# A two-layer trunk on eight cores: the depthwise convolution with four taps of 32 channels stacked on the partitions, and the prompts' attention heads mixed with the other group's projections

## The chip, the cores and the metric

The kernel runs on the 8 cores of one Trainium2 chip, each core with its own share of the tokens and no exchange between cores. The metric is the device time in microseconds (us) of the slowest core.

## What is computed

Two trunk layers over 32 prompts of 256 tokens and 2 samples of 1024 tokens, model width 1024. Layer 0 has, behind one input projection, a depthwise convolution of 31 taps over 512 channels and a differential attention of 4 heads. The part of the reference that the change touches:

```python
def conformer_conv(u, conv_w, conv_b, ln_g, ln_b):
    a, gt = jnp.split(u, 2, axis=-1)
    z = a * jax.nn.sigmoid(gt)
    z = lax.conv_general_dilated(z, conv_w, window_strides=(1,), padding=[(15, 15)],
        feature_group_count=CONV_CH) + conv_b          # 31 taps, 512 channels
    return jax.nn.silu(layer_norm(z, ln_g, ln_b))
...
    o = diff_attention(q, k_all, v_all, lam)           # softmax 0 minus lam * softmax 1
    o = rms_norm(o, subln_g) * (1.0 - lam_init)
    mixed = jnp.concatenate([conv_out, o.reshape(B, S, DIFF_WIDTH)], axis=-1) @ w_out
```

After that come the norm, the residual, a SwiGLU FFN of hidden width 2816, and layer 1 (windowed attention and FFN).

## The kernel before

Each core has 1280 output tokens: four prompts (1024 tokens, groups g=0 and g=1 of 512 tokens, that is two prompts each) and 256 tokens of a sample, which layer 0 computes on 512 (group g=2). Activations lie with the channels on the 128 partitions and the tokens along the free axis. A Python planner writes one list of steps by hand (`mix0_samples`, `mix0_prompts`, `rest_of_layer`, ...); each engine's program walks that list in order and takes from each step what is its own, so the list sets the order on every engine. Side work (norms, statistics) is put between matmul groups by `Timed` lists with due times.

Layer 0 runs so: projections of the sample group; the sample's attention, 40 steps (8 units of head and half of the queries, 5 steps of 256 keys each); the prompts' `glu` projections (value times sigmoid, input of the convolution); the prompts' q, k and v projections (24 matmul groups of 8); the prompts' attention, 16 units of one step; then `out_group` (8 groups of 8 matmuls) for g=2, 0, 1 with the norms, and the FFN.

One attention step is `score0` (L1049, 4 matmuls of 64 partitions x 256 columns into a pair of banks), the exponential on ScalarE (L1301, 1024 elements), and `pv0` (L1065, 8 matmuls). The last step of a unit is followed by `diff_end`: VectorE combines the two softmaxes out of banks 4 and 5 (L1531 to L1547; there is only this pair, so the next unit's `pv0` waits for it), ScalarE takes the inverse root (L1315, L1317), and VectorE scales (L1552). `turn0` (L1076) transposes.

The convolution is done on TensorE: for each of 4 blocks of 128 channels, VectorE builds 31 diagonal matrices of 128x128 (`diag`, L1523), and each tap is one matmul with its diagonal:

```python
ins = e.matmul(banks[s.bk[0]][:, :], diag_t[:, s.j, :], zs_v[:, s.c, s.j:s.j + 512], start=s.j == 0, stop=s.j == 30)
```

L1101 is this line for the sample group (124 matmuls of 512 columns, 3 or 4 in each attention step); L1090 that for the prompts (16 x 31 matmuls of 256 columns, one batch of 31 in each attention unit). `convln` is the layer norm over the convolution's channels, with the final silu (L1353) on ScalarE.

Weights come in pieces of 1 MB (bf16) through a ring of 3 slots (`NWB`), issued by GpSimd in the order in which the planner asked for them; a piece's load waits until the piece three before it is used up. `mod_piece` is a piece of the adaLN weights, used by 32 matmuls of 2 columns (L946). The line of all dense matmul groups is also L946. SyncE (SP) issues the loads of tokens (L1666) and the stores of k and v (L1674, L1679), in the order of the list.

Of the kernel before, what the change touches and what calls it, by code (L numbers as in the profile page):

```python
# [8 lines left out]
F32 = mybir.dt.float32  # L9
# [15 lines left out]
DGRP = ((0, 8), (8, 16), (16, 24), (24, 31))  # L25
# [93 lines left out]
class Schedule:  # L119
    def __init__(self):  # L120
        self.steps = []
        self.uses = [0] * 8
        self.evac = [False] * 8
        self.rr = list(range(8))
        self.rri = 0
        self.count = {}
        self.pieces = []

# [121 lines left out]
    def kvcast(self, s):  # L250

        self.add(s.kind[0] + "cast", **{k: s[k] for k in ("dst", "c", "g", "tl", "N") if k in s})
# [85 lines left out]
    def rest_of_layer(self, l, order, ready, nxt):  # L338
# [4 lines left out]
        ws = [self.piece("w_out%d" % l, i) for i in range(2)]  # L343
        last = []
        chains = []
        for k, g in enumerate(order):
            if l == 1 and k == 2:
# [3 lines left out]
            for us in self.out_group(l, g, ws, o, b, k == 0, k == 2, last, 4 + k % 2 if l == 0 else (6, 6, 5)[k]):  # L351
                next(heads, None)
                us += 0.2 if l == 0 else 1.1
                for side in ready + chains:
                    side.advance(us)
            for r in ready:
                r.finish()
            ready = []
# [37 lines left out]
    def mix0_samples(self):  # L396
# [38 lines left out]
        for i in range(2):  # L435
            w = self.piece("w_in", i)
            for cc in range(2):
# [3 lines left out]
                self.add("zvalid", c=i * 2 + cc)  # L441
        self.mark("proj0s")
# [10 lines left out]
        cj = [0, 0]  # L453
        cbk = None

        def conv_some(n):
            nonlocal cbk
            for _ in range(n):
                if cj[0] == 4:
                    return  # L460
                if cj[1] == 0:
                    self.add("diag", c=cj[0], ver="s")
                    cbk = self.bank(7)
                self.add("conv_s", c=cj[0], j=cj[1], bk=cbk)
                cj[1] += 1
                if cj[1] == 31:
                    self.add("conv_s_end", c=cj[0], bk=cbk)
                    cj[0], cj[1] = cj[0] + 1, 0

        for i in range(-1, 40):  # L470
# [12 lines left out]
            conv_some(4 if k == 0 else 3)  # L483
# [8 lines left out]
            if k == 2 and len(late) == 2 and i > 11:  # L492
                self.turn0("s", h - 1 if qh == 0 else h, 0, [x[1] for x in late], None)
                late = []
        conv_some(124)
        made[3].finish()
        self.turn0("s", 3, 0, [x[1] for x in late], None)
        self.mark("att0s")

    def diff_end(self, who, u, bo):  # L500
        o = self.n("os")
        self.add("diff_end", who=who, u=u, bo=bo, o=o, dn=self.n("dn"), td=self.n("td"))
        return o
# [13 lines left out]
    def convln(self, who, g, hver, hfree, banks, t0=0.0):  # L517
# [1324 lines left out]
```

## Time and profile before

| | us |
|---|---|
| median of 3 runs (1393.38 to 1395.79) | 1395.43 |
| the profiled execution's own time | 1395.34 |
| its span on the slowest core (core 0) | 1393.8 |
| spans of the other cores | 1379.8 to 1392.7 |
| TensorE busy on core 0 | 1176.6 (84%) |
| DVE (VectorE) / ACT (ScalarE) busy | 515.6 / 557.7 |

In rows of the profile PE is TensorE's matmuls and PEld its weight loads, DVE is VectorE, ACT is ScalarE, POOL is GpSimd. "idle before <-X" is time in which the engine stood still, and X is what ended it. PEclk is TensorE's granted clock as a share of 2.4 GHz.

### The profile page before, as it was taken

What the parts mean: (1) busy time and instruction counts of PE and PEld (TensorE: products, weight loads), DVE (VectorE), ACT (ScalarE), POOL (GpSimd) and SP (SyncE); (2) the same over time, 40 slices, a digit from 0 to 9 for tenths busy, and PEclk for the clock granted to TensorE, in tenths of its full rate; (3) what the DMA queues carried; (4) which work ended last, traced back from release to release, by engine and by line L of the source; (5) the groups of instructions that cost most, each with busy time, mean ns of one, the idle gap of its engine ahead of it and who ended that gap; (6) DMA issues with size and microseconds to landing.
All of it is one profiled execution on the core that took longest, in us unless ns stands there. A gap on an engine that the chain in (4) does not pass through costs nothing.

```text
span 1393.8 us, 22126 instructions; the slowest of 8 cores (1379.8 to 1393.8 us)
## 1 busy us (share of the span) xinstructions
PE 1176.6 (84%) x7490; PEld 608.2 (44%) x7602; DVE 515.6 (37%) x1113; ACT 557.7 (40%) x908; POOL 57.3 (4%) x110
## 2 busy tenths in 40 slices
PE   0569587788988779999999999897786989999995
PEld 0224344345773324444444444444443455555542
DVE  0244265214664565121220017547356412221053
ACT  1343554433336875111112236665577511112231
POOL 0100000000000000000000000100000000000000
PEclk9989898899998999999999999999998999999998
DMA  8856415057320110563554767603103043323585
GB/s 161 138 128 124 119 32 91 0 90 183 63 50 12 30 32 1 91 116 74 114 98 87 144 111 127 119 28 70 32 1 61 1 91 61 61 52 63 105 141 156
DMA packets 29563, 113.53 MB, mean 81 GB/s; under 512 B 4752, under 2 KB 7568, under 8 KB 21392
## 3 DMA queue, kind: packets, MB, share of 16 engines
q0 software_dynamic: 16800, 90.26, 36.7%
q1 hardware_dynamic: 12656, 21.86, 4.9%
q8 instruction: 66, 1.08, 0.3%
q14 instruction: 41, 0.34, 0.1%
HBM read 190.82 MB, written 11.53 MB: 145 GB/s over the span
## 4 chain that ended last, share of the span: by engine, by line
PE 66%; DMA 11%; DVE 8%; ACT 8%; issue 7%; DVEq 0%; ACTq 0%; POOL 0%; SPq 0%; POOLq 0%
PE ps L946 41%; PE ps L988 13%; PE ps L1090 3%; PE ps L966 3%; DMA s_wb<-w_in 2%; DMA s_x<-xs 2%; DMA s_x<-xp 2%; DMA s_wb<-w_down 1%; PE ps L1065 1%; DVE s_td L1419 1%; DVE s_td L1437 1%; PE ps L1101 1%; DMA s_h<-xs 1%; ACT s_u L1242 1%; ACT s_sqr L1225 1%
## 5 line engine op out<-in xcount | busy, mean ns | idle before, releaser
L946 PE MATMUL ps<-s_u,s_wb 128*128 128x512 bf16 (+2 forms) x3149 | 670.6, 368 | 39.7 <-ACT s_u L1242 14.5
L946 PEld LDWEIGHTS ps<-s_u,s_wb 128*128 128x128 bf16 x3216 | 313.2, 100 | 370.2 <-issue 75.6
L988 PE MATMUL ps<-s_h,s_wb 128*128 128x512 bf16 (+1 forms) x1035 | 217.6, 363 | 6.9 <-DMA s_wb<-w_down 5.6
L1262 ACT ACTIVATE s_p<-ps 128x512 f32<-128x512 f32 (+2 forms) x148 | 81.3, 553 | 323.4 <-PE ps L946 323.3
L1449 DVE TENSOR_TENSOR s_h<-s_p,ps 128x512 bf16<-128x512 f32 (+1 forms) x132 | 84.9, 644 | 315.0 <-PE ps L946 301.3
L988 PEld LDWEIGHTS ps<-s_h,s_wb 128*128 128x128 bf16 x1056 | 102.9, 98 | 111.7 <-issue 9.6
L966 PE MATMUL ps<-s_sqr,s_ones 128*128 128x512 bf16 (+1 forms) x135 | 50.4, 395 | 70.4 <-ACT s_sqr L1225 70.2
L1301 ACT ACTIVATE s_p<-ps 128x1024 bf16<-128x1024 f32 x88 | 89.2, 1021 | 14.4 <-PE ps L1123 7.1
L1419 DVE SCALAR_TENSOR_TENSOR s_td<-s_x,s_mpar,s_rstd 128x512 f32<-128x512 f32 (+1 forms) x96 | 65.3, 724 | 26.0 <-ACT s_rstd L1234 25.6
L1242 ACT ACTIVATE s_u<-s_td,s_mpar 128x512 bf16<-128x512 f32 (+1 forms) x88 | 57.7, 698 | 29.3 <-DVE s_td L1419 28.4
L1441 DVE TENSOR_TENSOR s_x<-s_x,s_td 128x512 f32<-128x512 f32 (+1 forms) x96 | 62.2, 648 | 10.7 <-DVE s_td L1437 0.9
L1090 PE MATMUL ps<-s_h,s_diag 128*128 128x256 bf16 x496 | 59.2, 277 | 6.2 <-ACT s_h L1332 4.2
L1437 DVE SCALAR_TENSOR_TENSOR s_td<-s_h,s_mpar,s_rstd 128x512 f32<-128x512 f32 (+1 forms) x64 | 45.6, 713 | 42.3 <-ACT s_rstd L1234 42.3
L1254 ACT ACTIVATE s_h<-ps 128x512 f32<-128x512 f32 (+1 forms) x64 | 36.0, 562 | 57.1 <-PE ps L988 35.0
L1090 PEld LDWEIGHTS ps<-s_h,s_diag 128*128 128x128 bf16 x496 | 47.5, 99 | 17.2 <-issue 10.4
L1225 ACT ACTIVATE s_sqr<-s_h 128x512 bf16<-128x512 f32 (+1 forms) x84 | 49.0, 601 | 11.1 <-DMA s_h<-xs 7.6
L966 PEld LDWEIGHTS ps<-s_sqr,s_ones 128*128 128x128 bf16 x140 | 13.8, 99 | 89.9 <-issue 80.1
L1254 ACT ACTIVATE s_u<-ps 128x512 f32<-128x512 f32 (+1 forms) x28 | 15.0, 536 | 90.4 <-PE ps L988 86.2
L1397 DVE TENSOR_TENSOR s_mpar<-ps,s_const 128x8 f32<-128x8 f32 x24 | 3.9, 164 | 123.4 <-PE ps L946 122.7
L1225 ACT ACTIVATE s_diag<-s_x 128x512 bf16<-128x512 f32 (+1 forms) x72 | 42.0, 598 | 15.4 <-DVE s_x L1441 10.0
L1065 PE MATMUL ps<-s_h,s_p 128*128 128x129 bf16 x448 | 36.5, 227 | 10.0 <-DVE s_td L1541 8.4
L1437 DVE SCALAR_TENSOR_TENSOR s_td<-s_u,s_mpar,s_rstd 128x512 f32<-128x512 f32 (+1 forms) x28 | 18.8, 670 | 69.5 <-ACT s_rstd L1234 69.5
(124 smaller groups left out, 885.1 us busy)
## 6 DMA issues: line engine op xcount, KB each, us to landing
s_wb<-modw POOLq DMA_DIRECT2D x24, 1024.0 KB, 11.4
s_wb<-w_gu POOLq DMA_DIRECT2D x22, 1024.0 KB, 9.1
s_wb<-w_down POOLq DMA_DIRECT2D x32, 704.0 KB, 6.8
s_wb<-w_in POOLq DMA_DIRECT2D x10, 1024.0 KB, 9.2
s_x<-xp SPq DMA_DIRECT2D x2, 2048.0 KB, 32.3
s_wb<-w_out POOLq DMA_DIRECT2D x4, 1024.0 KB, 9.1
yT<-s_x SPq DMA_DIRECT2D x16, 256.0 KB, 4.5
s_wb<-w_qkv POOLq DMA_DIRECT2D x3, 1024.0 KB, 10.7
```

The lines of the kernel that those rows point to most:

```text
L946: ins = e.matmul(out, a, b, start=i == 0, stop=i == len(pairs) - 1)
L966: e.matmul(banks[s.bk[0]][:, 0:s.W], ones_t[:, :], sq_slot(s.sq, s.W), start=s.first, stop=s.last).then_inc(*pe_done.up())
L988: ins = e.matmul(banks[s.bk[0]][:, 0:s.W], v[:, j, :], hid(j, s.g, s.W), start=j == 0, stop=j == JC - 1)
L1090: ins = e.matmul(banks[s.bk[0]][:, si * 256:(si + 1) * 256], diag_t[:, j, :], zb_v[:, s.c, s.s, j:j + 256], start=j == 0, stop=j == 30)
L1225: e.activation(out=sq_slot(s.sq, s.W), in_=src, func=AF.Square).then_inc(*act_done.up())
L1242: e.activation(out=h_of(s.hver, s.g)[:, s.c, 0:s.W], in_=td_t[:, s.td % N_TD, 0:s.W], func=AF.Identity, bias=par(s.l, s.nB, s.c, s.ci)).th ...
L1262: e.activation(out=ta_slot(s.ta)[:, 0:s.W], in_=banks[s.bg[0]][:, 0:s.W], func=AF.Silu if k == "gu" else AF.Sigmoid).then_inc(*act_done.up())
L1301: e.activation(out=pp_slot(s.p).rearrange("p (a b) -> p a b", a=2), in_=ps[:, s.bl[0]:s.bl[0] + 2, :], func=AF.Exp, scale=0.125).then_inc( ...
L1419: e.scalar_tensor_tensor(td_t[:, s.td % N_TD, 0:s.W], src, par(s.l, s.nA, s.c, s.ci), rstd_t[:, s.rn % N_RS, 0:s.W], ALU.mult, ALU.mult).t ...
L1437: e.scalar_tensor_tensor(td, m_of(s.mver, s.g, s.c, s.W), par(s.l, s.nG, s.c, s.ci), rstd_t[:, s.rn % N_RS, 0:s.W], ALU.mult, ALU.mult).th ...
L1441: e.tensor_tensor(xs, xs, td, ALU.add).then_inc(*dve_done.up())
L1449: e.tensor_tensor(hid(s.j, s.g, s.W), ta_slot(s.ta)[:, 0:s.W], banks[s.bu[0]][:, 0:s.W], ALU.mult).then_inc(*dve_done.up())
```

## The change

1. The convolution takes 32 channels of one block at a time, with four neighbouring taps stacked on the partitions. A copy of the input (`z4s`, `z4p`) holds, for a quarter `a` of the channels, the 32 channels four times, shifted by 0, 1, 2 and 3 tokens. A matmul then contracts 128 partitions (4 taps x 32 channels) into 32 output channels; 8 such tap groups cover 31 taps (a 32nd is zero), for 4 quarters: 32 matmuls for 512 tokens of one block, the four quarters to partitions 0, 32, 64, 96 of one bank. There are 12 such jobs (4 for the sample, 8 for the prompts). 
2. The copies are made by DMA from SBUF to SBUF, issued by SP, 16 for each job (4 quarters x 4 shifts). The sample's 64 are issued after the prompts' tokens; the prompts' (step `spread`) go through two slots (`N_ZQ`).
3. The 32 builds of diagonals are gone; 4 builds of `taps` of the same kind, 128x512 each, stand beside the sample's projections.
4. The `conv` jobs stand at 4 places of the sample's attention and among the q, k and v projections of prompt group 0 (`JOBS0`). The heads of group 0 are mixed with the projections of group 1, the heads of group 1 with `out_group` of the sample. Four `mod_piece` move from the prompts' attention into the sample's.
5. A unit's inverse root and scaling (`diff_rt`, `diff_os`) are written one unit later for the prompts, and one or two steps later for the sample; `diff_end` keeps its result in a ring of its own (`w_slot`). The layer norm of the convolution is split in two lists (sums, and apply with silu).
6. k and v of layer 0 are staged in a ring of 4 (`N_KV`), not each in a place of its own.

```diff
+            elif k == "conv":
+                bank_free(s.bk)
+                e.wait_ge(*V.at(("z4", s.who, s.g, s.c)))
...
+                for j in range(NTAP):
+                    for a in range(4):
+                        z = z4s_v[:, s.c, a, 4 * j:4 * j + 512] if s.who == "s" else z4p_v[:, s.zq % N_ZQ, a, :, 4 * j:4 * j + 256]
+                        ins = e.matmul(banks[s.bk[0]][a * 32:(a + 1) * 32, :], taps_t[:, s.c * 4 + a, j, :], z, start=j == 0, stop=j == NTAP - 1)
...
+            if k == "spread":
+                e.wait_ge(*V.at(("z", "p", s.g, s.c)))
+                if s.zq >= N_ZQ:
+                    e.wait_ge(*V.at(("zqfree", s.zq - N_ZQ)))
+                n = s.zq % N_ZQ
+                for a in range(4):
+                    for r in range(4):
+                        e.dma_start(out=z4p_v[r * 32:(r + 1) * 32, n, a, :, :], in_=zb_v[a * 32:(a + 1) * 32, s.c, 2 * s.g:2 * s.g + 2, r:r + 284]).then_inc(*z4p_in[n].up(16))
...
-            conv_some(4 if k == 0 else 3)
+            if i in (16, 22, 28, 34):
+                self.conv("s", 2, (i - 16) // 6, self.bank(7), None)
...
+            if k == 1 and u > 3:
+                self.mod_piece(0, 4 + u, 6)
+            if k == 1:
+                self.diff_os()
...
+            self.conv("p", g, c, self.bank(6 + done % 2), zq)
+            done += 1
+            if done + N_ZQ - 1 < 8:
+                self.spread(*jobs[done + N_ZQ - 1])
+
+        for k, us in enumerate(proj(0)):
+            if k in JOBS0:
+                job()
+            if done > 3:
+                lns[0].advance(us)
+        lns[0].finish()
+        while done < 8:
+            job()
...
+        dense = proj(1)
+        for i, _ in enumerate(heads(0)):
+            next(dense, None)
+            if i % 2 == 1:
+                next(dense, None)
+            lns[1].advance(3.0)
+            if i > 2:
+                applies[0].advance(1.2)
...
+        out = self.out_group(0, 2, ws, "o0", "b0", True, False, last, 7)
+        for i, _ in enumerate(heads(1)):
+            applies[1].advance(1.2)
+            if i > 0:
+                next(out, None)
```

What stands in a row on TensorE in the sample's attention: before, a step is a score, 3 taps of the convolution (L1101) and the product with v (L1065).

```order
L1049 MATMUL ps<-s_h 128x256 x4
L1101 MATMUL ps<-s_h,s_diag 128x512 x3
L1065 MATMUL ps<-s_h,s_p 128x129 x8
L1049 MATMUL ps<-s_h 128x256 x4
L1101 MATMUL ps<-s_h,s_diag 128x512 x3
L1065 MATMUL ps<-s_h,s_p 128x129 x8
```

And of the change, around the second of the four jobs (L1171 is the new convolution, L1130 the score, L1146 the product with v, L1027 with s_sc an adaLN piece):

```order
L1146 MATMUL ps<-s_h,s_p 128x129 x8
L1027 MATMUL ps<-s_sc,s_wb 128x2 x32
L1130 MATMUL ps<-s_h 128x256 x4
L1171 MATMUL ps<-s_h,s_taps 32x512 x32
L1146 MATMUL ps<-s_h,s_p 128x129 x8
L1130 MATMUL ps<-s_h 128x256 x4
L1146 MATMUL ps<-s_h,s_p 128x129 x8
```

Most steps have lost their taps; one step in six has 32 short ones in one piece.

What SP issues: before, the prompts' tokens, then the stores of k and v of layer 0.

```order
L1666 DMA s_x<-xp 128x8x512 x2
L1674 DMA k0T<-s_h 128x512 x8
L1679 DMA v<-s_h 128x512 x8
```

Of the change, the same place (L1755 and L1766 are the copies; L1773 and L1783 the stores):

```order
L1747 DMA s_x<-xp 128x8x512 x2
L1755 DMA s_h<-s_h 32x540 x64
L1766 DMA s_h<-s_h 32x2x284 x32
L1773 DMA k0T<-s_h 128x512
L1766 DMA s_h<-s_h 32x2x284 x16
L1773 DMA k0T<-s_h 128x512
L1766 DMA s_h<-s_h 32x2x284 x16
L1773 DMA k0T<-s_h 128x512
```

From the third job of the prompts on, 16 copies stand between two stores, and they wait for a convolution on TensorE to end.

ScalarE in the prompts' heads: before, a unit is this (L1301 exponential, L1315 and L1317 the root, L1324 the transpose's way out, L1332 the convolution's).

```order
L1301 ACTIVATE s_p<-ps 128x1024
L1332 ACTIVATE s_h<-ps,s_const 128x512
L1315 ACTIVATE s_den<-s_den 128x2
L1317 ACTIVATE s_den<-s_den 128x2
L1324 ACTIVATE s_u<-ps,s_lamw 128x512
```

Of the change, in the heads of group 0 (L1384 exponential, L1352 and L1360 the projections' way out for k and v, L1342 that for q, L1407 that of the transpose, L1428 the silu of the convolution's norm):

```order
L1352 ACTIVATE s_h<-ps 128x512
L1428 ACTIVATE s_u<-s_td,s_const 128x512
L1384 ACTIVATE s_p<-ps 128x1024
L1398 ACTIVATE s_den<-s_den 128x2
L1400 ACTIVATE s_den<-s_den 128x2
L1342 ACTIVATE s_h<-ps 128x512
L1360 ACTIVATE s_h<-ps 128x512
L1428 ACTIVATE s_u<-s_td,s_const 128x512
L1384 ACTIVATE s_p<-ps 128x1024
```

The unit's exponential now stands beside one or two evacuations of the projections and, in four units of each group, a silu.

## Rows read from the trace of the kernel before

**Rows 1.** The page's first line.
```profile
span 1393.8 us, 22126 instructions; the slowest of 8 cores (1379.8 to 1393.8 us)
```

**Rows 2.** Busy time by stretch; the first columns are stretch and its length.
```profile
136.40:243.80 107.40, 77.55 (x752) 42.83 (x767) 56.34 (x142) 58.46 (x85) 2.12 (x4) 0.89 0.39 84
243.80:289.50 45.70, 33.86 (x134) 13.98 (x135) 13.67 (x24) 21.23 (x26) 0.53 (x1) 0.89 0.12 24
289.50:331.00 41.50, 41.29 (x189) 18.68 (x191) 7.27 (x17) 14.33 (x24) 1.59 (x3) 1.00 0.69 152
331.00:421.00 90.00, 76.74 (x849) 62.94 (x849) 58.08 (x203) 33.10 (x66) 2.65 (x5) 0.98 0.37 72
421.00:447.00 26.00, 22.41 (x85) 9.13 (x88) 10.49 (x19) 18.75 (x32) 0.00 (x0) 0.83 0.01 2
447.00:553.00 106.00, 86.99 (x362) 37.03 (x368) 64.25 (x95) 76.88 (x120) 1.06 (x2) 0.93 0.11 21
```

**Rows 3.** TensorE on the convolution: L1101 by stretch, L1090 grouped by line.
```profile
136.40:243.80 107.40, 34.61 (x111) 9.47 (x124) 0.89 0.39 84
...
L1090 PE MATMUL ps<-s_h,s_diag 128*128 128x256 bf16 x496 | 59.2, 277 | 6.2 <-ACT s_h L1332 4.2 <-DVE s_diag L1523 1.3 <-issue 0.2
```

**Rows 4.** TensorE in order of time, sample attention: start, us, what, idle before.
```profile
161.93 0.61 PE L1065 MATMUL ps<-s_h,s_p 128*128 128x129 bf16 x8 [0.70 <-DVE s_td L1541]
...
182.13 0.62 PE L1065 MATMUL ps<-s_h,s_p 128*128 128x129 bf16 x8
182.68 0.39 PE L1049 MATMUL ps<-s_h 64*128 64x256 bf16 x4
183.00 0.82 PE L1101 MATMUL ps<-s_h,s_diag 128*128 128x512 bf16 x3
```

**Rows 5.** ScalarE in order of time, same stretch.
```profile
178.38 1.01 ACT L1301 ACTIVATE s_p<-ps 128x1024 bf16<-128x1024 f32 x1
...
186.91 0.20 ACT L1315 ACTIVATE s_den<-s_den 128x2 f32<-128x2 f32 x1 [2.71 <-DVE s_td L1547]
...
187.34 1.94 ACT L1301 ACTIVATE s_p<-ps 128x1024 bf16<-128x1024 f32 x2
...
237.46 1.02 ACT L1301 ACTIVATE s_p<-ps 128x1024 bf16<-128x1024 f32 x1 [0.51 <-PE ps L1049]
```

**Rows 6.** TensorE in order of time: a score and an adaLN piece, prompts' attention.
```profile
386.13 0.39 PE L1049 MATMUL ps<-s_h 64*128 64x256 bf16 x4
...
391.16 0.94 PE L946 MATMUL ps<-s_sc,s_wb 128*128 128x2 bf16 x32
```

**Rows 7.** The chain that ended last: start, us, what; projections.
```profile
303.53 10.74 PE ps L946 x49
```

**Rows 8.** SP's issues, ns min/median/max, and time to landing: tokens, k0T, v.
```profile
L1666 SPq DMA_DIRECT2D s_x<-xp x2: 378/481/584, 120.5 to 120.9; - x2
...
L1674 SPq DMA_DIRECT2D k0T<-s_h x8: 332/332/757, 306.0 to 318.1; - x8
...
DMA to landing us min/median/max: 5.0/7.3/12.0
...
DMA to landing us min/median/max: 1.7/3.4/12.1
```

**Rows 9.** Landing of two weight pieces issued at 593.6 and 594.4.
```profile
DMA to landing us min/median/max: 9.3/11.3/13.4
```

**Rows 10.** ScalarE grouped by line, 136.4 to 553.
```profile
L1301 ACT ACTIVATE s_p<-ps 128x1024 bf16<-128x1024 f32 x56 | 56.5, 1021 | 6.9 <-PE ps L1049 6.8
...
L1353 ACT ACTIVATE s_u<-s_td,s_const 128x512 bf16<-128x512 f32 x12 | 9.4, 808 | 0.7 <-DVE s_td L1586 0.6
...
L1353 ACT ACT_TABLE_LOAD x5 | 6.4, 1283 | 6.4 <-DVE s_td L1586 6.4
...
L1267 ACT ACTIVATE s_h<-ps 128x512 bf16<-128x512 f32 x8 | 4.8, 597 | 9.0 <-PE ps L946 9.0
```

**Rows 11.** VectorE busy in the stretch of one unit's end, sample attention.
```profile
206.10:209.75 3.65, 2.52 (x13) 1.00 0.02 2
```

More of the change, by code:

```diff
@@ L606, in mix0_prompts @@
-        self.mod_end(0, 1)
-        self.turn0("p", 3, 1, late, "proj0p")
+        jobs = [(g, c, self.n("zq")) for g in range(2) for c in range(4)]
+        for job in jobs[:N_ZQ]:
+            self.spread(*job)
+        self.run(glu(1), ca)
+        ca.finish()
+        self.set_rr(range(4))
+        wk, wq, wv = [self.piece("w_in", k) for k in (3, 2, 4)]
+        lns, applies = zip(*[self.convln("p", g, "b0", "proj0p_%d" % g, banks) for g, banks in ((0, (4, 5)), (1, (6, 7)))])
+        staged = []
@@ new lines, in mix0_prompts, with heads @@
+        self.mark("proj0p_0")
+        self.set_rr((2, 3))
+        late = []
+        def heads(g):
+            units = [(h, s) for h in range(4) for s in (2 * g, 2 * g + 1)]
+            held = None
+            for i in range(9):
+                now = held
+                if i < 8:
+                    h, s = units[i]
+                    held = (h, s, self.n("pp"))
+                    self.add("score0", who="p", h=h, q=s * 256, kt=s * 2, bl=self.bank(0), bh=self.bank(1), p=held[2], first=s % 2 == 0)
+                if now is not None:
+                    h, s, p = now
+                    ob = (self.bank(4), self.bank(5))
+                    self.add("pv0", who="p", h=h, kt=s * 2, p=p, bo=ob, first=True, last=True, vfirst=h == 0)
+                    late.append(((h, g), self.diff_end("p", 8 * g + i - 1, ob)))
+                if len(late) > 3:
+                    (hp, gp), two = late[0][0], [x[1] for x in late[:2]]
+                    del late[:2]
+                    self.turn0("p", hp, gp, two, "proj0p_%d" % gp)
+                yield
@@ new lines, in mix0_prompts @@
+        dense = proj(1)
[6 more added lines that the diff above has]
+                applies[0].advance(1.2)
+        for _ in dense:
+            pass
+        lns[1].finish()
+        applies[0].finish()
+        self.mark("proj0p_1")
+        ws = [self.piece("w_out0", i) for i in range(2)]
+        last = []
+        out = self.out_group(0, 2, ws, "o0", "b0", True, False, last, 7)
@@ L611, in mix1 @@
+        for i, _ in enumerate(heads(1)):
+            applies[1].advance(1.2)
+            if i > 0:
+                next(out, None)
+        self.diff_os()
+        for _ in out:
+            pass
+        applies[1].finish()
+        while late:
+            (hp, gp), two = late[0][0], [x[1] for x in late[:2]]
+            del late[:2]
+            self.turn0("p", hp, gp, two, "proj0p_%d" % gp)
+        return ws, last
     def mix1(self, chain):
```

342 lines of the change are left out of this document (176 added, 166 removed).

## The prediction, made before the changed kernel ran

> **What bounds the kernel now.** I read the page's first line, then busy time by stretch, then TensorE and ScalarE in order of time inside the stretches that the change touches, then the chain that ended last and SP's issues. The span is 1393.8 us [rows 1]. Nothing before 136.4 (sample projections) or after 553 (dense FFN work) changes beyond a few us, so the argument is about 416.6 us in six stretches [rows 2]: sample attention 107.4, glu 45.7, projections 41.5, prompts' heads 90.0, the first `out_group` 26.0, and 106.0 in which the other two `out_group`, the norms and the first FFN groups mix. TensorE is busy 338.8 us of these.
>
> Three things are to be seen. In the projections TensorE is full: 41.3 busy of 41.5, and 49 matmuls of 512 columns take 10.74 us on the chain, 0.219 each [rows 2, 7]. In the prompts' heads it is full too, but with the convolution: 59.2 of 90 us [rows 3]. In the sample's attention a step is 0.55 for the product with v, 0.32 for the score and 3 x 0.22 for the taps, so 1.53 us [rows 4], while two exponentials back to back take 1.94 [rows 5], 0.93 to 1.0 each: TensorE leads there because of the taps. At a unit's end ScalarE waits 2.7 us for VectorE's sum before it may take the root, and the next exponentials stand behind it [rows 5].
>
> **The convolution's price.** Before: 34.6 us of TensorE in the sample, 59.2 in the prompts [rows 3]. After: 12 jobs of 32 matmuls of 512 columns. One after another these would be 32 x 0.219 = 7.0 us a job, 84 in all, no gain. If the four quarters, which use different columns of the array, run together, a job is 8 x 0.219 = 1.75 us. The nearest row is the score: its four matmuls alternate between two halves of the rows, and all four take 0.39 us; four in a row would start three times 256/512 x 0.219 = 0.11 apart and last some 0.6 [rows 6, 7]. So different parts of the array do run together here. Can the instructions come fast enough? 32 pairs of load and matmul take 0.94 us [rows 6], 0.03 a pair, and a job has 0.055 for each. I take 2.0 us a job, with 0.25 for starting and for the change of shape, so 24 us in all; bounds 1.75 and 7.0.
> The Trainium skill, TensorE: Matmul & The Clock Gate, Part 3 (Packing small matmuls), states that three column tiles of 512 columns gave 2.38 times the speed, an efficiency of 0.79; by it a job would be about 2.2 us, my estimate from that page, and the sum 2 us longer. No run here shows it yet.
>
> **Sample attention.** From step 12 (178.4) to step 39 (237.5) there are 27 steps in 59.1 us [rows 5]. After: 27 steps at 1.0 (the exponential, since score and product are 0.87), four jobs at 2.0, eight adaLN pieces at 0.94 (four of them moved here) and five unit ends at 0.7 [rows 4, 6] make 46; ScalarE catches up behind jobs and pieces, about 4. That is 42, a gain of 17. In the first 12 steps ScalarE has the prompts' squares and leads; there two unit ends give back 2.7 each, 5. At the end the transpose that held glu back is written after two glu steps, a gain of about 4.5 (a unit's end and the transpose, 3.65 as in [rows 11], and the turn). 107.4 - 17 - 5 - 4.5 = 81. The builds of diagonals leave VectorE; nothing waits for the four `taps` builds, which stand beside projections.
> Weights: the eight adaLN pieces now come every 2.5 steps, some 4 to 5 us; three are prefetched. Two loads issued 0.8 us apart land after 9.3 and 13.4, so 4.9 apart [rows 9]. The ring just keeps up: 0 to 5 us of waiting, I take 0.
>
> **Glu.** TensorE has 33.9 busy in 45.7 [rows 2]; sigmoid and silu alternate on ScalarE, and each change of function loads a table, 1.28 [rows 10]. After, the silus come in two pairs in the second half and not one by one: four table loads less, 5 us, and the norm's chain starts with its sums ready. I take 34; bounds 30 and 42.
>
> **Projections of group 0 with 8 jobs.** 12 groups at 1.75 are 21, 8 jobs 16, sums 2: 39 if nothing waits. But the copies must keep pace. SP needs 0.33 to 0.58 for an issue [rows 8]; 16 copies at 0.4 and a store are 7 us a job, and a landing takes 1.7 or more [rows 8]. TensorE wants a job every 2 x 1.75 + 2.0 = 5.5. Two slots are ahead; from the third job on SP is the bound: 4 + 6 x 7 + 2 = 48. With 0.33 it is 44, with 0.5 and landings of 7.3 it is 60. I take 48. On SP the stores of k and v stand behind the copies; the ring of four staging places would be late next, but a place comes round only after four projections, some 15 us and more.
>
> **Heads of group 0 with projections of group 1.** TensorE: 8 x 0.87, 21 for the projections, sums and transposes 3: 31. ScalarE: 8 exponentials 8, 12 evacuations at 0.6, roots 3, squares and statistics 4, transposes 2, four silus at 0.81 with two table loads each, 13.5 [rows 10]: 38. VectorE: 8 unit ends at 2.52 busy in 3.65 [rows 11], casts 3.5, sums and applies 9: 35 to 41. Three engines near equal, in order, with one bank pair for scores and one for products: I take 45; bounds 38 and 52.
>
> **Heads of group 1 with `out_group`.** TensorE 22 to 24; ScalarE 8 exponentials, 8 copies, 8 squares, roots, transposes and silus, 36; VectorE 31 to 35: I take 42, bounds 36 and 48.
>
> **The last stretch.** The same 106 us, with the convolution's applies no longer in it: 106.0 has 87.0 busy [rows 2]. I take 96, bounds 92 and 106.
>
> **Sum.** 81 + 34 + 48 + 45 + 42 + 96 = 346, against 416.6: 70.6 less. The profiled execution took 1395.34 and the median is 1395.43, so the two are as one: 1395.3 - 70.6 = 1324.7, predicted 1325.
>
> **The rivals.**
> 1. *The columns don't run together* (7.0 a job). Speaks for it: no row shows column parts, only row parts. Sample attention +4 x 5 x 0.8 = 16; projections 21 + 56 + 2 = 79 and not 48, +31. 1325 + 47 = 1372, still faster, since the stalls that went are apart from it.
> 2. *The copies gate more* (issue 0.5, landings 7.3 beside weight loads), with a late adaLN piece: +12 and +5, and some in the heads: 1345. For it: the time of k0T's landings. Against: these were 256 KB each, the copies 35 KB.
> 3. *Slower than before: the copies run one after another.* The Trainium skill, DMA: Bandwidth & Descriptors, Rules for kernel authors, says that under 64 KB a DMA is mostly overhead. As a mechanism here: if each copy took the shortest landing, 1.7 [rows 8], before the next began, a job would need 27 us, six jobs 163, and the stretch 169 and not 48: 1325 + 121 = 1446. Against it: eight stores were issued in 12 us, 1.7 apart, and landed after 7.3 in the median [rows 8], so several are under way at once. It decides from about 1.2 us a copy on (six jobs of 19.2 us and 4 of start are 119, 71 more than 48).
> 4. *Mixing goes better* and the last stretch too (its lower bounds, 38 + 36 + 92): 1305.
>
> **How the numbers follow.** Forecast case 0.58 (1300 to 1348, its sizes' bounds partly cancelling); rival 2 0.19; rival 1 0.11; rival 4 below 1300 0.06; rival 3 0.04; the change does next to nothing 0.02. The range 1299 to 1362 leaves out rival 1 and rival 3 and the edges, some 0.2. A measurement of this kernel tells 0.2% (2.8 us) from no change. Faster 0.94, same 0.01, slower 0.05.
>
> **What the profile will show.** Right: the new convolution's 32 matmuls in about 2 us; steps of about 1 us in the sample's attention; TensorE waiting for copies before the prompts' jobs from the fifth on, a few us each; full ScalarE and VectorE in the two mixed stretches, TensorE at 60 to 70%; the dense stretch beginning near 482. Wrong: jobs of 4 us and more; waits for weights of over 5 us at the adaLN pieces; a mixed stretch above 52 us; k and v places that hold ScalarE.

## The result and the profile after

The changed kernel took 1376.3 us, the median of three runs (1373.93 to 1379.85), against 1395.6 before: a ratio of 0.986, 95% interval 0.984 to 0.988. It is faster, but by some 19 us and not by 70. (A fourth run had one die at a lower clock, 1509.83 us; such runs are left out here and below.)

The profiled execution, its page's first line and the chain that ended last, by engine and by line (before: span 1393.8 in [rows 1]):

```profile
span 1372.4 us, 21968 instructions; the slowest of 8 cores (1353.9 to 1372.4 us)
...
PE 62%; DMA 11%; ACT 10%; issue 7%; DVE 6%; SPq 4%; DVEq 0%; ACTq 0%; POOL 0%; POOLq 0%
PE ps L1027 40%; PE ps L1069 14%; SPq L1766 4%; DMA s_wb<-w_in 3%; PE ps L1047 2%; DMA s_x<-xs 2%; DMA s_x<-xp 2%; ACT s_p L1384 1%; PE ps L1146 1%; PE ps L1171 1%; ACT s_u L1313 1%; DMA s_h<-xs 1%; ACT s_sqr L1296 1%; DVE s_td L1500 1%; DMA s_wb<-modw 1%
```

A new name stands third in the chain that ended last: SP's queue, at L1766, the line of the prompts' copies, with 4% of the span. Before, SP's queue had 0% of the chain. Next, busy time by stretch, the view of [rows 2]: stretch, its length, busy time of TensorE, its weight loads, VectorE, ScalarE and GpSimd (instructions in brackets), TensorE's granted clock as a share of the full one, DMA share and GB/s. The rows are sample attention, glu, projections of group 0 with the jobs, heads 0 with projections of group 1, heads 1 with the sample's `out_group`, and the rest up to the dense FFN work.

```profile
135.40:231.60 96.20, 67.75 (x893) 41.10 (x893) 38.92 (x121) 57.96 (x82) 4.23 (x8) 0.77 0.71 139
231.60:273.80 42.20, 35.13 (x141) 14.59 (x142) 16.93 (x41) 21.00 (x28) 1.06 (x2) 0.87 0.49 92
273.80:350.20 76.40, 47.65 (x360) 18.57 (x360) 7.89 (x19) 16.48 (x26) 0.00 (x0) 0.81 0.35 88
350.20:397.90 47.70, 32.73 (x220) 15.23 (x217) 30.85 (x110) 36.96 (x57) 1.58 (x3) 0.93 0.48 96
397.90:437.70 39.80, 29.95 (x192) 14.47 (x193) 23.96 (x95) 34.71 (x58) 0.00 (x0) 0.89 0.07 19
437.70:531.90 94.20, 82.53 (x361) 35.61 (x360) 57.09 (x84) 69.04 (x111) 1.06 (x2) 0.96 0.12 23
sum 396.50, PE 295.75 PEld 139.57 DVE 175.65 ACT 236.15 POOL 7.93; mean PE 49.29 PEld 23.26 DVE 29.27 ACT 39.36 POOL 1.32
```

The sum is 396.5, against 416.6 before and 346 in the prediction. The last three rows are 47.7 + 39.8 + 94.2 = 181.7, where 45 + 42 + 96 = 183 was forecast. The first three are 96.2 + 42.2 + 76.4 = 214.8, where 81 + 34 + 48 = 163 was forecast. So all of the 50 us that are missing lie in the first three: 28 in the projections, 15 in the sample's attention, 8 in the glu.

The job itself came out as predicted. TensorE in order of time, with the first prompts' job between two groups of the glu and the projections, and one at the lower level of the clock:

```profile
275.56 1.91 PE L1171 MATMUL ps<-s_h,s_taps 128*32 128x512 bf16 x32
277.41 3.63 PE L1027 MATMUL ps<-s_u,s_wb 128*128 128x512 bf16 x16
...
301.96 3.61 PE L1171 MATMUL ps<-s_h,s_taps 128*32 128x512 bf16 x32 [4.92 <-DMA s_h<-s_h]
```

From its start to the next start are 1.85 us for 32 matmuls of 512 columns, against 7.0 (32 x 0.219) one after another: the four quarters run together, 3.8 times as fast, an efficiency of 0.95. The bracket of the last row, a wait of 4.92 us for copies, is the trouble. TensorE's waits for copies over the whole stretch of the projections (us in total, times, longest), and then SP's queue in order of time in the same place (start, us from the first to the last of a run of equal issues, and their number):

```profile
PE ps L1171 <- DMA s_h<-s_h: 28.8, 6, 8.0
```

```profile
276.40 0.36 SPq L1773 DMA_DIRECT2D k0T<-s_h  x1
277.58 10.91 SPq L1766 DMA_DIRECT2D s_h<-s_h  x16
288.59 0.52 SPq L1773 DMA_DIRECT2D k0T<-s_h  x1
289.27 11.24 SPq L1766 DMA_DIRECT2D s_h<-s_h  x16
300.61 0.52 SPq L1773 DMA_DIRECT2D k0T<-s_h  x1
301.29 10.01 SPq L1766 DMA_DIRECT2D s_h<-s_h  x16
```

```profile
L1766 SPq DMA_DIRECT2D s_h<-s_h x128: 585/586/1817, 240.2 to 344.6; - x128
...
DMA to landing us min/median/max: 1.9/1.9/5.9
```

From 277.6 on SP has next to no gap: 16 copies take 10.0 to 11.2 us, 0.63 to 0.70 each, and the next set begins 0.7 us after the start of the store between them. A job comes every 11 to 12 us, whatever TensorE could do. A landing takes 1.9 us in the median, near the shortest in [rows 8], 1.7. And SP was idle from 261.7 to 276.4, through the second half of the glu, since both slots were full. More slots, filled in that time, were not tried.

### The profile page after: what moved, and what is told of

Its sections match the earlier page's. It is cut to its first block, busy times and chain, and to the rows that moved or that the text cites. A ratio compares the mean times of both kernels' runs of the same rounds, so it can differ in the third digit from the quotient of the medians.

```text
span 1372.4 us, 21968 instructions; the slowest of 8 cores (1353.9 to 1372.4 us)
## 1 busy us (share of the span) xinstructions
PE 1140.2 (83%) x7366; PEld 563.5 (41%) x7366; DVE 483.6 (35%) x1089; ACT 571.0 (42%) x919; POOL 57.2 (4%) x110
## 4 chain that ended last, share of the span: by engine, by line
PE 62%; DMA 11%; ACT 10%; issue 7%; DVE 6%; SPq 4%; DVEq 0%; ACTq 0%; POOL 0%; POOLq 0%
PE ps L1027 40%; PE ps L1069 14%; SPq L1766 4%; DMA s_wb<-w_in 3%; PE ps L1047 2%; DMA s_x<-xs 2%; DMA s_x<-xp 2%; ACT s_p L1384 1%; PE ps L1146 1%; PE ps L1171 1%; ACT s_u L1313 1%; DMA s_h<-xs 1%; ACT s_sqr L1296 1%; DVE s_td L1500 1%; DMA s_wb<-modw 1%
## 5 line engine op out<-in xcount | busy, mean ns | idle before, releaser
L1027 PE MATMUL ps<-s_u,s_wb 128*128 128x512 bf16 (+2 forms) x3216 | 681.3, 369 | 30.9 <-ACT s_u L1313 13.5
L1027 PEld LDWEIGHTS ps<-s_u,s_wb 128*128 128x128 bf16 x3216 | 313.0, 100 | 366.8 <-issue 74.3
L1384 ACT ACTIVATE s_p<-ps 128x1024 bf16<-128x1024 f32 x88 | 89.4, 1022 | 27.9 <-PE ps L1130 20.2
L1171 PE MATMUL ps<-s_h,s_taps 128*32 128x512 bf16 x384 | 34.1, 518 | 28.8 <-DMA s_h<-s_h 28.8
L1146 PE MATMUL ps<-s_h,s_p 128*128 128x129 bf16 x448 | 40.7, 243 | 18.5 <-ACT s_p L1384 7.9
L1329 ACT ACTIVATE s_u<-ps 128x512 f32<-128x512 f32 (+1 forms) x28 | 15.0, 536 | 90.8 <-PE ps L1069 90.8
L1296 ACT ACTIVATE s_taps<-s_x 128x512 bf16<-128x512 f32 (+1 forms) x72 | 42.0, 599 | 14.8 <-DVE s_x L1522 7.7
L1146 PEld LDWEIGHTS ps<-s_h,s_p 128*128 128x128 bf16 x448 | 30.8, 108 | 34.4 <-issue 33.8
## 6 DMA issues: line engine op xcount, KB each, us to landing
s_wb<-modw POOLq DMA_DIRECT2D x24, 1024.0 KB, 11.3
s_h<-s_h SPq DMA_DIRECT2D x128, 35.5 KB, 1.9
```

Source lines behind the costliest of these rows:

```text
L1027: ins = e.matmul(out, a, b, start=i == 0, stop=i == len(pairs) - 1)
L1146: ins = e.matmul(banks[s.bo[qt][0]][:, j * 129:(j + 1) * 129], pp_slot(s.p)[:, a:a + 128], v0v[s.who][:, s.kt + t, s.h, 0:129], start=s.fi ...
L1296: e.activation(out=sq_slot(s.sq, s.W), in_=src, func=AF.Square).then_inc(*act_done.up())
L1384: e.activation(out=pp_slot(s.p).rearrange("p (a b) -> p a b", a=2), in_=ps[:, s.bl[0]:s.bl[0] + 2, :], func=AF.Exp, scale=0.125).then_inc( ...
```

## The experiments

The changed kernel's own ratio, 0.986, is what each ratio below is to be compared with; 0.001 is 1.4 us.

**Two ways to ease SP.** The first keeps every copy and gives half of them, from the third job on, to GpSimd:

```diff
-                for a in range(4):
+                for a in range(2 if s.zq >= 2 else 4):        # SP
...
+                    for a in range(2, 4):                      # GpSimd, behind the load of w_in for v
+                        for r in range(4):
+                            e.dma_start(out=z4p_v[...], in_=zb_v[...]).then_inc(*z4q_in[m].up(16))
```

> The changed kernel, with 8 of the 16 copies of each of the prompts' jobs 3 to 8 issued by GpSimd and the other 8 still by SP (both wait for z and for the slot as before; GpSimd's stand between the load of the w_in piece for v and the loads of w_out0). Theory A (SP's issuing is what the jobs wait for: 16 copies and a store take 10 to 11.2 us there, 28.8 us of waits in the stretch of group 0's projections, 76.4 us long): 8 copies and a store are about 5.5 us, a job of projection pair and convolution 5.5 to 7, the waits fall to 0 to 6 us, the stretch to about 50 us, the kernel to about 1352 us. Theory B (the transfers themselves, or their landing, are what is late, because they share the DMA engines with weight loads and with each other): the waits stay at 20 us or more and the time within 5 us of 1378. Theory C (GpSimd issues a copy slower than SP, over 1.3 us each): the waits move to GpSimd's copies and the stretch comes out between 65 and 80.

The second issues only half of them, in all eight jobs. It leaves out two quarters of the channels, in whose place TensorE reads the other two again:

```diff
-                for a in range(4):
+                for a in range(2):
...
-    z = ... z4p_v[:, s.zq % N_ZQ, a, :, 4 * j:4 * j + 256]
+    z = ... z4p_v[:, s.zq % N_ZQ, a % 2, :, 4 * j:4 * j + 256]
```

> The changed kernel, with only 8 of the 16 copies of each prompts' job issued (the quarters a = 2 and 3 are left out of the computation's input: TensorE reads the quarters 0 and 1 in their place, with the same 32 matmuls). Theory A (SP's issuing): as with the copies split, the stretch about 50 us and the kernel about 1352 us; the time of 8 copies and a store on SP about half of 10 to 11.2. Theory B (transfer or landing): half the bytes too, so it would gain about as much; the two theories are told apart by the run with the split, which keeps all the bytes. If this one gains clearly more than the split, GpSimd's issues or the bytes cost something.

The split took 1345.4 us, ratio 0.964 (0.962 to 0.966), 30 us less than the changed kernel. Half the copies took 1343.3, ratio 0.963 (0.961 to 0.965). The two agree within their intervals, though one moves all the bytes and the other half: the bytes cost nothing that shows here, the issues on SP do. The split kernel by stretch (sample attention, glu, projections, and the last three together):

```profile
136.20:232.50 96.30, 67.79 (x884) 40.74 (x884) 38.78 (x119) 57.88 (x82) 4.23 (x8) 0.77 0.70 140
232.50:272.30 39.80, 32.44 (x150) 14.36 (x150) 17.09 (x42) 21.19 (x29) 1.06 (x2) 0.95 0.53 105
272.30:318.60 46.30, 39.74 (x360) 16.35 (x361) 8.03 (x19) 16.38 (x26) 26.06 (x48) 0.96 0.59 145
318.60:499.90 181.30, 146.29 (x772) 66.25 (x768) 111.81 (x289) 140.77 (x226) 2.72 (x5) 0.93 0.20 42
```

The stretch of the projections is 46.3 us, where 76.4 stood and 48 had been forecast, and the granted clock in it is 0.96 where it was 0.81: with most of the waits gone TensorE is nearly always at its full level, and its busy time falls from 47.7 to 39.7 us. That is why 30 us came back, more than the 28.8 us of waits less the 6.6 that are left. SP and GpSimd in order of time, in the split kernel, and what TensorE waits for:

```profile
276.11 5.63 SPq L1781 DMA_DIRECT2D s_h<-s_h  x8
...
282.52 6.45 SPq L1781 DMA_DIRECT2D s_h<-s_h  x8
```

```profile
282.03 4.27 POOL L1729 DMA_DIRECT2D s_h<-s_h  x8 [0.60 <-PE ps L1174]
...
PE ps L1174 <- DMA s_h<-s_h: 6.6, 3, 4.3
```

GpSimd needs 0.53 us for a copy, less than the 0.70 and 0.81 of SP beside it. Theories B and C fall; A holds, with 7 us more than it gave.

**What makes an issue dear.** Each copy writes two runs of 284 elements a row. One run of 572 halves them; to find room, the ring for k and v has three places.

```diff
-z4p_v[r * 32:(r + 1) * 32, n, a, :, :], in_=zb_v[a * 32:(a + 1) * 32, s.c, 2 * s.g:2 * s.g + 2, r:r + 284]
+z4p_v[r * 32:(r + 1) * 32, n, a, :], in_=H[a * 32:(a + 1) * 32, z:z + 572]      # z: where row c, sequence 2g, column r begins
```

> The changed kernel with each of the prompts' copies as one run of 572 elements a row (both sequences and the 4 columns between them) instead of two runs of 284: the same 16 copies a job, the same bytes but for 0.7%, half the runs; to make room, the ring of staging places for k and v has 3 places instead of 4. Theory R (SP's 0.63 us a copy is made by the number of runs that it has to describe, 64): 16 copies fall from 10 to 11.2 us to 6 to 8, the stretch of the projections from 76 to 52 to 60 us, the kernel to 1355 to 1362. Theory I (a price for an instruction, whatever its shape): the copies stay at 0.58 to 0.7 us and the kernel within 3 us of 1376; 3 places could cost a few us more.

It took 1374.6 us, ratio 0.984 (0.981 to 0.986), which is not apart from the changed kernel, and SP in order of time says why:

```profile
276.92 10.66 SPq L1769 DMA_DIRECT2D s_h<-s_h  x16
287.68 0.51 SPq L1776 DMA_DIRECT2D k0T<-s_h  x1
```

The runs were halved indeed: the page counts 4096 DMA packets less, 32 for each of the 128 copies. Theory R falls, and of theory I this much is shown: neither the number of runs nor, by the two runs before, the bytes set SP's price. A store of 256 KB beside it costs 0.33 to 0.52, so not every instruction has this price either; what makes the copy from SBUF to SBUF dearer stays open.

**Is mixing worth it?** The projections of group 1 whole ahead of the heads, `out_group` whole behind them; the heads' scores use two pairs of banks in turn, as before:

```diff
-        for i, _ in enumerate(heads(0)):
-            next(dense, None)
-            if i % 2 == 1:
-                next(dense, None)
-            lns[1].advance(3.0)
+        for us in dense:
+            lns[1].advance(us)
...
+        for i, _ in enumerate(heads(0)):
+            applies[0].advance(1.2)
...
         for i, _ in enumerate(heads(1)):
             applies[1].advance(1.2)
-            if i > 0:
-                next(out, None)
```

> The changed kernel without its mixing: the projections of group 1 run whole ahead of the heads of group 0, the first out_group whole behind the heads of group 1, and the heads' scores alternate between two pairs of banks as before. Convolution, copies and all else stay. My prediction took the three stretches as 45 + 42 + 96 and they came out 47.7 + 39.8 + 94.2. Theory M (mixing is worth what the sum said): projections of group 1 alone are 21 to 23 us, 16 heads' units at 2.4 to 3.6 us (VectorE's unit end) 38 to 58 us, the out_group 22 to 26, 81 to 107 in place of 87.5; I expect 97, the kernel 10 us slower than the changed one, 1386. Theory N (with the taps gone from the heads mixing brings nothing, since ScalarE and VectorE are the bound in it): within 3 us of 1376, or faster.

> The changed kernel without its mixing, as in the run before (1395), and with the prompts' copies split between SP and GpSimd. It tells whether the two costs are apart. If they are: 1395 less the 30 us that the split gave, 1364 to 1366. If a late copy was partly hidden by something that mixing changes, another number; below 1360 would mean that mixing is worth less once the copies are in time.

Without mixing, 1395.1 us, ratio 0.999 (0.998 to 1.000): the new convolution with its copies on SP, and nothing mixed, is as fast as the kernel before. Without mixing and with the split, 1367.6, ratio 0.978 (0.973 to 0.983). So mixing is worth 0.013 to 0.014, 18 to 20 us, with either way of copying, and the split 29 to 31 us, with or without mixing: the two are apart. Theory M holds, and mixing is worth more than the 10 us that I gave it. By stretch, without mixing: projections of group 1, all heads, and the rest to the dense work, 203.6 in place of 181.7. Then what TensorE waits for in the heads:

```profile
351.90:375.00 23.10, 22.66 (x104) 10.23 (x104) 5.73 (x12) 10.37 (x18) 1.06 (x2) 0.97 0.35 73
375.00:442.00 67.00, 27.91 (x221) 18.01 (x222) 46.72 (x183) 51.76 (x78) 0.53 (x1) 0.54 0.23 55
442.00:555.50 113.50, 101.88 (x435) 44.17 (x442) 59.62 (x95) 80.43 (x131) 1.06 (x2) 0.94 0.10 19
```

```profile
PE ps L1139 <- DVE s_taps L1613: 19.0, 9, 2.7
PE ps L1139 <- ACT s_den L1391: 7.5, 3, 2.8
PE ps L1123 <- ACT s_h L1353: 6.5, 1, 6.5
```

With the taps gone from the heads they don't shrink to TensorE's work: 16 units take 67 us, 4.2 each, with TensorE at 42% and mostly at the lower level (0.54), since nearly every product has to wait: nine of them 19.0 us in all for VectorE's unit end (L1613), two more for VectorE, four for ScalarE. That is the hole that mixing fills.

**The sample's attention.** Three runs asked why it took 96 us and not 81. One leaves out four of the eight adaLN pieces, one adds matmuls to keep TensorE busy, one changes the order.

```diff
+    if s.l == 0 and s.i > 7:                      # pieces 8 to 11: no load (w=None), four small matmuls on a constant
+        for fc in range(4):
+            group(s.bk, banks[s.bk[0]][:, fc * 2:fc * 2 + 2], [(ones_t[:, :], sc_t[:, 0:2])])
+        continue
```

> The changed kernel without the adaLN pieces 8 to 11 of the sample's attention: their four loads of 1 MB and 28 of the 32 small matmuls of each are left out (four small ones on a constant stand in their place), so the output's modulation is not the reference's. The sample's attention took 96.2 us where I forecast 81. Theory A (loads and pieces crowd it: the DMA engines are busy to 0.97 and more from 190 us on, and the pieces are low work for TensorE, whose granted clock was 0.83, 0.83 and 0.71 there): the stretch falls to 86 or less and the glu stretch to 38, the kernel by 12 us or more to 1366. Theory B (the length is set by the granted clock, at whose lower level product, score and job take twice as long, and it is low since TensorE has less to do): the stretch falls by the four pieces' own time, 4 to 8 us, and the kernel to about 1371. Theory C (the unit ends on VectorE): by 4 us or less.

```diff
+            if i > 11 and (i - 16) % 6 > 1:
+                self.add("fill", bk=self.bank(7))      # one matmul, ones_t by 512 columns of k0s
```

> The changed kernel with one more matmul of 128x512 behind the product in most steps from the 13th on of the sample's attention, into the bank of the jobs, whose result nobody reads. Theory B (the granted clock is low because TensorE has less to do than before; a step at the lower level is 1.1 for the product, 0.64 for the score, so TensorE leads there): with the filler the granted clock goes to 0.93 or more, as before, a step is 1.1 to 1.2 us, a job 1.85 us, and the stretch 86 to 92 us, the kernel 1368 to 1376 in spite of 5 us more of work. Theory A (something else sets the length, and the clock does not follow the work): each filler adds 0.22 to 0.43, the stretch 100 to 106, the kernel 1382 to 1388.

```diff
-            if i in (16, 22, 28, 34):
-                self.conv("s", 2, (i - 16) // 6, self.bank(7), None)
+            if i in (15, 20, 25, 30):
+                self.conv("s", 2, (i - 15) // 5, self.bank(7), None)
...
             if k == 4:
...
-                if u > 2 and u < 7:
-                    self.mod_piece(0, 1 + u, 6)
+            if k == 3 and u > 2 and u < 7:
+                self.mod_piece(0, 1 + u, 6)
```

> The changed kernel with the sample's four jobs at the first step of the 4th to 7th unit (ahead of the product that waits there for VectorE's 3.65 us of unit end) instead of at steps 17, 23, 29, 35, and the adaLN pieces 4 to 7 one step earlier, so that no piece stands between a unit's last product and that wait. Theory D (what is missing in the sample's attention is TensorE's order: 10 us of its waits lie at unit ends, 3.09 at the longest, while jobs and pieces are put where it does not wait): the four jobs fill four of these waits, 1.2 to 3 us each; the stretch falls from 96 by 5 to 8 us, the kernel to 1370 to 1374. Theory B (the granted clock alone: TensorE works through its 46 to 51 us of busy time at 0.7 to 0.83 and is the leader anyhow): the waits go elsewhere, ScalarE's idle time stays about 18 us, the stretch moves by less than 2 us and the kernel by less than 3 from 1376.

Without the pieces: 1371.4 us, ratio 0.983 (0.981 to 0.985), the stretch 90.8 and the glu behind it 37.3 at a clock of 1.00. With the filler: 1375.3, ratio 0.986 (0.984 to 0.987), in sum nothing gained and nothing lost by 20 more matmuls; the stretch was 98.7 (a wait of 2.6 us for a weight piece in it), the glu 39.7. With the new order: 1373.1, ratio 0.984 (0.981 to 0.986), whose interval reaches the changed kernel's; in the profile the stretch is 92.1 and the dense work begins at 526.6 instead of 531.9. TensorE in order of time, changed kernel first, then the new order:

```profile
178.77 1.03 PE L1146 MATMUL ps<-s_h,s_p 128*128 128x129 bf16 x8 [3.09 <-DVE s_h L1620]
179.73 0.61 PE L1130 MATMUL ps<-s_h 64*128 64x256 bf16 x4
180.26 3.61 PE L1171 MATMUL ps<-s_h,s_taps 128*32 128x512 bf16 x32
```

```profile
177.03 1.91 PE L1171 MATMUL ps<-s_h,s_taps 128*32 128x512 bf16 x32
180.19 0.61 PE L1146 MATMUL ps<-s_h,s_p 128*128 128x129 bf16 x8 [1.25 <-DVE s_h L1620]
...
215.41 0.94 PE L1027 MATMUL ps<-s_sc,s_wb 128*128 128x2 bf16 x32 [2.61 <-DMA s_wb<-modw]
```

In the changed kernel TensorE waits 3.09 us at the unit's end, and the granted clock is at its lower level right behind it: the job takes 3.61. In the new order the job stands in that wait and takes 1.91, at the full level; so the order saves twice. Later in the same run a weight piece is late, 2.61 us, and behind it the clock is low to the end. So theory D's mechanism is there, with 4.1 us of the 5 to 8 that it gave.

What the clock is worth can be read where two runs do the same steps at different levels. The first two rows are the 12 steps from the second to the fourth job, in the changed kernel and with the filler; the third is three units of five steps in the new order, from the first to the fourth job:

```profile
193.19:218.74 25.55, 23.04 (x347) 14.50 (x346) 15.13 (x45) 14.99 (x20) 2.64 (x5) 0.77 1.01 163
197.92:220.80 22.88, 19.55 (x351) 12.93 (x354) 14.74 (x44) 14.89 (x20) 2.65 (x5) 1.00 1.03 160
177.03:204.98 27.95, 23.95 (x442) 15.55 (x440) 20.29 (x59) 18.35 (x26) 2.64 (x5) 1.00 0.71 125
```

At a clock of 1.00 instead of 0.77 the 12 steps took 2.7 us less, though eight filler matmuls (1.8 us at 0.22) stand in them. So the clock was worth about 4.5 us there, an estimate. The run with the filler lost this again elsewhere: 1.9 us more ahead of the first job, 1.2 between the first and the second, and 2.1 behind the fourth, where the late piece is. Theory B of the filler's run had the mechanism right and its sum wrong. Its numbers also fit the run without pieces: 5.4 us less, of which the pieces' own time (0.94 to 1.04 each) is 4. The 86 us of that run's theory A were not reached. In the new order a unit with a job and one or two pieces takes 9.3 us at the full level, with TensorE busy 86% of it.

**The glu.** The first two casts of the sample's norm ahead of the first glu step, and six banks in its second half:

```diff
+        cl.advance(1.7)
         self.run(glu(0), cl)
...
+        self.set_rr(range(6))
         self.run(glu(1), ca)
```

> The changed kernel with two edits in the glu stretch: the first two casts and squares for the sample's norm are written ahead of the first glu step (so that VectorE and ScalarE do them while TensorE is in it), and the second half of the glu has six banks instead of four. Theory G (the 42.2 us where I forecast 34 come from TensorE's waits there: 3.24 for the cast and 1.91 + 0.52 + 1.39 for the bank of a product that waits behind table loads): the stretch falls by 5 to 7 us, the kernel to about 1370. Theory H (it is the granted clock of 0.87, with two groups at 5.75 and 5.99 us instead of 3.45): under 2 us.

1374.4 us, ratio 0.984 (0.982 to 0.986). The stretch is 36.7 and not 42.2, which is theory G's size, but only half of its mechanism: the wait for the cast is gone, while the waits for banks are 5.2 us and were 3.8, and the granted clock is 0.96 in place of 0.87, which was theory H. Most of the gain is gone again at the end: in the profiled runs the dense work begins 5.1 us earlier and takes 4.4 longer, with 9.8 us of waits for weights in it (3.3 of them for w_down) in place of 4.8 (0.5).

**All that helped, together,** and then the pieces begun earlier:

> The changed kernel with three edits together that were run one by one: the prompts' copies split between SP and GpSimd, the sample's jobs at the first step of a unit with the pieces one step earlier, and the glu stretch with its first two casts ahead and six banks. If their gains add (1376 to 1346 from the split; by the profiles 4.1 us in the sample's attention and 5.5 us in the glu stretch), the dense stretch begins at about 490 and the kernel takes 1336 to 1340. If what the last two gave is lost again in the dense FFN work, where the earlier start meets weights that are not there (3 to 5 us of waits for w_down and w_gu appeared in each of them), it stays at 1342 to 1345.

```diff
-            if k == 3 and u > 2 and u < 7:
-                self.mod_piece(0, 1 + u, 6)
-            if k == 1 and u > 3:
-                self.mod_piece(0, 4 + u, 6)
+            if i in (8, 11, 14, 18, 23, 28, 33, 36):
+                self.mod_piece(0, 4 + (8, 11, 14, 18, 23, 28, 33, 36).index(i), 7 if i < 15 else 6)
```

> The kernel of the run with the three edits together (1342 us), with the eight adaLN pieces of the sample's attention begun earlier and spread evenly: behind the products of steps 9, 12, 15, 19, 24, 29, 34 and 37 instead of 17 to 39 (the first three into the jobs' bank, which is free by then). In that run GpSimd waits 50.6 us, to 185.0, before it may load the next weights, since the first piece is used only then, and from 190 to 229 the DMA engines are busy all the time; the seventh piece is waited for 3.12 us at 215.8, and from there on the granted clock is 0.68. Theory W (my forecast of 0 us for the weights was wrong, and the wait and the low clock behind it come from their late use): no wait for a piece, the end of the attention at the full clock, the stretch 4 to 7 us shorter, the kernel at 1335 to 1338. Theory X (the clock falls there whatever stands there, and pieces in the first steps delay ScalarE's squares): the stretch within 2 us, the kernel at 1340 to 1343.

The three edits together took 1342.0 us, ratio 0.960 (0.956 to 0.964), the fastest kernel here that computes everything, though its interval meets the split's alone. The number is that of the expectation's second guess, but its reason is not what the profile shows. The dense work begins at 496.6 and not at 490, only 3.3 us before the split's 499.9, so the gain is missing ahead of it: attention and glu are 2.0 and 2.7 us shorter than in the split, the stretches behind them 2.5 longer. The dense work itself takes 841.5 us, 2.6 less than the split's, with 5.3 us of waits for w_down and 4.6 for w_gu (7.0 and 4.2 in the split's). The earlier pieces took 1342.9, ratio 0.962 (0.961 to 0.964): no gain, and the attention is 96.3 us against 94.3, as theory X had it. TensorE in order of time, where that kernel's attention ends:

```profile
221.61 0.40 PE L1131 MATMUL ps<-s_h 64*128 64x256 bf16 x4
221.93 1.05 PE L1147 MATMUL ps<-s_h,s_p 128*128 128x129 bf16 x8
222.91 0.61 PE L1131 MATMUL ps<-s_h 64*128 64x256 bf16 x4
225.30 1.03 PE L1147 MATMUL ps<-s_h,s_p 128*128 128x129 bf16 x8 [1.78 <-DVE s_h L1623]
```

No piece is waited for any more, GpSimd loads the fourth at 168.2 and not at 185.0, and still the clock falls at 221.9. So the late piece is not what the clock needs to fall, and that half of theory W falls. Its other half, that the wait of 3.1 us for a piece is lost time, was not tested cleanly, since the edit brought waits of its own: the first job waits 3.17 us for VectorE to take a piece out of the jobs' bank and then runs at the lower level (3.60), and the unit end above costs 1.78.

## Why the prediction was wrong

**The step that failed** is "the copies must keep pace": 16 copies at 0.4 and a store, 7 us a job. The size was taken between 0.33 and 0.58, what SP's stores and token loads show in [rows 8], but a copy from SBUF to SBUF costs SP 0.63 to 0.70, 10.0 to 11.2 us for 16, and a job came every 11 to 12. The form of the term was right: SP's queue was the bound from the third job on. Six sets of copies at 11.3 instead of 7 are 26 us of the 28 that the stretch was over. The upper end that the prediction gave (0.5 an issue, 60 us) was still too low, since no row had shown this kind of copy; and it left out that TensorE, waiting, would be at the lower level for part of the time (0.81), though that is hidden as long as SP is the bound. The split shows both: 30 us come back and the stretch is 46.3, near the 48 of the prediction. The other 23 us of the 50 lie in two stretches where a step failed as well.

**Sample attention, 96 and not 81.** Its first part (12 steps, 42.0 to 37.0) gave the 5 us that it should, and the end gave 3.0 (6.3 to 3.3) instead of 4.5. The 27 steps between took 56 us and not 42 (59 before). The step that failed is "ScalarE catches up behind jobs and pieces": it was to lead at 1.0 a step and to win back 4 of 46 us. It didn't, since TensorE leads even at the full level (busy 86% of such units, ScalarE 66%). By the new order's run, four units with a job at 9.3 us are 37, and the seven other steps at 0.87 with a piece 7: 44 us, an estimate. The other 12 us are order and clock, for which the sum had nothing beyond 3.5 for unit ends: waits at unit ends of up to 3.1 us with the job behind them, and a granted clock of 0.79 over the 56 us. The clock's part is some 4.5 us in 12 of the steps, as above; for the whole it stays open, and so does what makes the clock fall near 222 in the last run. "The ring just keeps up, 0 us" was nearly right: 0.4 us of waits in the changed kernel, 2.6 and 3.1 where the attention ran faster.

**Glu, 42 and not 34.** The step that failed is "four table loads less". ScalarE's table loads in this stretch, before and after (sigmoid, silu, the norm's statistics; number, us in total):

```profile
L1262 ACT ACT_TABLE_LOAD x4 | 5.1, 1283 | 4.8 <-PE ps L946 4.7
L1353 ACT ACT_TABLE_LOAD x3 | 3.8, 1283 | 5.5 <-DVE s_td L1586 5.5
L1344 ACT ACT_TABLE_LOAD x1 | 1.3, 1283 | 3.1 <-DVE s_td L1575 3.1
```

```profile
L1337 ACT ACT_TABLE_LOAD x4 | 5.1, 1283 | 3.2 <-PE ps L1027 3.1
L1428 ACT ACT_TABLE_LOAD x2 | 2.6, 1283 | 2.4 <-DVE s_td L1667 2.4
L1419 ACT ACT_TABLE_LOAD x1 | 1.3, 1283 | 3.1 <-DVE s_td L1656 3.1
```

That is eight before and still seven after: the silus come in two pairs where there had been three groups, which saves a load before and one behind, but the statistics are now followed by a sigmoid, which needs its load back, and not by a silu. So this term is 1.3 us and not 5. TensorE waits 3.24 us for a cast that VectorE does only behind the first product of the glu, a wait that stood there before too (3.25), and 3.8 for banks (8.5 before); some 4 go to two groups at the lower level (5.75 and 5.99 us for 16 matmuls, 3.62 at the full one).

**What held.** The job: 2.0 forecast, 1.85 measured. The Trainium skill, TensorE: Matmul & The Clock Gate, Part 3 (Packing small matmuls), states 2.38 times the speed for three column tiles, which is 0.79 for each; four had 0.95 here. The stretch of heads 0 with projections 1 (47.7 for 45), of heads 1 with `out_group` (39.8 for 42) and the last one (94.2 for 96). That their sum is right within 1.3 us is in part luck, since the misses have both signs, and the two mixed stretches were not as full as forecast: ScalarE was busy 77 and 87% of them, VectorE 65 and 60%, TensorE 69 and 75%. Waits for copies came from the third of the prompts' jobs on, as in the sum, and not from the fifth.

**The rivals.** Rival 1 (columns one after another) fell with the first job. Rival 2 named the right term and direction, copies that gate more, with less than half of its size (12 of 28 us). Rival 3 had copies that cost SP time one by one; it put the price at the landing (1.7), and it was the issue (0.63 to 0.70), with the landings side by side. Its 1.2 us a copy, from which the kernel would be slower, was not reached. The Trainium skill, DMA: Bandwidth & Descriptors, Rules for kernel authors, says that under 64 KB a DMA is mostly overhead; for copies of 35.5 KB the runs agree in kind, since half the copies and all the copies from two queues took the same time. Without the mixing nothing is left of the gain, ratio 0.999. Two side sums were off: rival 4's lower bounds make 1308 and not 1305, and 0.33 an issue makes the projections 40 and not 44.

## What to carry to other kernels

Where a change replaces arithmetic by many small transfers, price it by the issues on the queue that makes them, with a row for that very kind of transfer, and if there is none, take as upper end more than the dearest issue seen. A queue with time to spare is cheap help: GpSimd, which issues the weights, took half of the copies of six jobs, and that gave 30 us for a dozen lines. Work that TensorE can do at any time belongs into the known waits of a chain (a unit's end): there it filled the wait and ran at the full level as well, 4.1 us of the stretch in the profile, though the kernel's 3 us are not clear of noise.

## What the runs showed of the hardware

- A copy from SBUF to SBUF (35.5 KB, 32 rows) costs SP 0.585 us of issue and 0.63 to 0.70 from one to the next (up to 0.81 with GpSimd copying beside it), 0.53 on GpSimd; halving the runs in each changed nothing. It lands 1.9 us after its issue (median 2.4 and 2.5 with both queues at it).
- Four column tiles of 32 with 512 columns run together: 32 matmuls in 1.85 us at the full level of the clock, 3.8 times the speed of one after another, and in 3.6 at the lower one.
- Time won ahead of the dense work did not all come back, and why is open. The two kernels that reached it 5 us earlier took 4.1 and 4.4 us longer in it, with 5.0 and 3.3 us of waits for w_down in place of 0.5; but the kernel with the three edits, which reached it 35 us earlier, took only 1.0 us longer, with 5.3 of them.
